# One order of work against another in an eight-core hybrid block: gate blocks, forget-gate head and the low parts of the output weights

### What is the reference?

```python
u = rmsnorm(h, pre_norm_w)                       # 1024 tokens x 1024
p = einsum('bsd,de->bse', u, w_in)               # 1024 -> 6144
lru_x, lru_gate, q, f_raw, v, hgrn_gate = split(p)
xc = causal_depthwise_conv(lru_x, conv_w, conv_b)        # 4 taps
y_lru = rg_lru(xc, w_a, b_a, w_x, b_x, lam) * silu(lru_gate)
    # r, i = sigmoid(block-diagonal 256x256 products of xc);  a = exp(-8 r softplus(-lam))
    # h[t] = a[t] h[t-1] + sqrt(1 - a[t]^2) (i xc)[t]
f = lb + (1 - lb) * sigmoid(f_raw)
o = hgrn2_chunked(silu(q), 1 - f, v, log(f))             # 8 heads, matrix state 128x128
y_hgrn = rmsnorm(o) * silu(hgrn_gate)
y = einsum('bsm,md->bsd', concat([y_lru, y_hgrn]), w_out)
h = h + rmsnorm(y, post_norm_w)
```

### What does the change do?

No product, function or transfer of the main path is added or dropped, except that `rst` comes from TensorE now. Five things change.

1. **The start.** `lower_bounds` moves ahead of the second eviction; `scaled(2)` moves ahead of the `rst` step and `conv_low(1)` behind `taps(2)`. `token_columns` no longer multiplies and reduces 128x1024 on VectorE: TensorE multiplies eight 128x128 pieces of `rstd_b` with one column of the identity (`rstd_columns`, between slab X2 and slab X3), and VectorE copies 8 columns.
2. **The gate blocks.** VectorE evicts slab 2b+5 (`scaled`) and reads the quarter ahead of both sets of taps. ScalarE loads the sigmoid table ahead of `first_tap`, and the high part that stood ahead of the table goes in between R and I of the second tile. GpSimd's low part goes behind the two `gated_input`.
3. **The head of the forget gates.** VectorE finishes head 0 (`suffix_sums`, `keys`, `decayed_keys`) ahead of the last `lru_scan`. ScalarE puts `gate_sigmoid(0)` and the high parts later. TensorE transposes the decayed keys at once, and the queries (`GT[0]`) after `state(1)`; the copy of the queries and the high part behind it move with them.
4. **Quarter 10** goes ahead of `keys_t(6)` on TensorE, and ahead of the last `suffix_sums` on VectorE.
5. **The low parts of `w_out`** are all made by VectorE, in six halves, interleaved with the reads of the last states and scores. GpSimd does none.

```diff
@@ gpsimd @@
                 for b in range(NB):
-                    low_part(e); e += 1
                     gated_input(2 * b)
                     gated_input(2 * b + 1)
+                    low_part(e); e += 1
...
-                for n, i in enumerate((3, 2)):
-
-                    pool.wait_ge(wout_high, n + 1)
-                    TT(WOl[i][:], WO[i][:], WOh[i][:], ALU.subtract).then_inc(wout_low_pool, 1)
@@ scalar @@
-                def lru_gates(i):
+                def lru_gates(i, high_between=False):
...
                     A(R[i % 2][:], mix[0][:], ACT.Sigmoid, bias=col(par, BA, i)).then_inc(r_ready, 1)
+                    if high_between:
+                        high_part()
...
+                    table(SIGMOID)
                     if not last:
                         first_tap(2 * b + 3)
-                        high_part()
-                    table(SIGMOID)
                     lru_gates(2 * b)
-                    lru_gates(2 * b + 1)
+                    lru_gates(2 * b + 1, not last)
...
                     forget_gate(2 * p)
-                    if p == 0:
-                        high_part()
-                        gate_sigmoid(0)
                     table(LOG_EXP)
                     log_f(2 * p)
-                    if p == 3:
+                    if p in (0, 3):
                         high_part()
                     hist_decay(2 * p)
                     table(SIGMOID)
+                    if p == 0:
+                        gate_sigmoid(0)
                     forget_gate(2 * p + 1)
-                    if p == 0:
-                        act.wait_ge(gate_transposed, 1)
-                        A(QO[:], mix[0][:], ACT.Copy).then_inc(queries_ready, 1)
-                    else:
+                    if p:
                         high_part()
...
                     if p == 0:
+                        act.wait_ge(gate_transposed, 1)
+                        A(QO[:], mix[0][:], ACT.Copy).then_inc(queries_ready, 1)
                         high_part()
@@ vector @@
                 scaled(0)
                 taps(0)
+                lower_bounds()
                 scaled(1)
                 taps(1)
+                scaled(2)
                 token_columns()
-                lower_bounds()
+                taps(2)
                 conv_low(1)
-                scaled(2)
-                taps(2)
...
                         if b < NB - 2:
-                            taps(2 * b + 4)
                             scaled(2 * b + 5)
                         quarter(b + 1)
                         if b < NB - 2:
+                            taps(2 * b + 4)
                             taps(2 * b + 5)
...
                 lru_scan(2 * NB - 2)
+                suffix_sums(0)
+                keys(0)
+                decayed_keys(0)
                 lru_scan(2 * NB - 1)
...
+                low_out(3, 0)
                 last_state(6)
                 scores(4)
                 last_state(7)
-                low_out(0)
+                low_out(3, 1)
+                low_out(2, 0)
+                low_out(2, 1)
                 dve.wait_ge(o2_high, 1)
                 TT(o2l[:], o2s[:], o2h[:], ALU.subtract).then_inc(o2_low, 1)
-                low_out(1)
+                low_out(1, 0)
+                low_out(1, 1)
@@ tensor @@
+                def rstd_columns():
+
+                    pe.wait_ge(rstd_ready, 2)
+                    for c in range(KD):
+                        ins = M(mix[1][:, c:c + 1], rstd_b[:, c_[c]], ident[:, 0:1], start=True, stop=True)
+                    ins.then_inc(rstd_cols_done, 1)
...
                 values(2, [0])
-                transposed(GT[0], (gate_silu_ready, 1), (factor_squared, KD))
-                values(2, [1])
-                keys_t(0, (queries_ready, 1))
-                values(2, [2, 3])
+                keys_t(0, (factor_squared, KD))
+                values(2, [1, 2, 3])
                 state(0, st0, (quarter_read, 4))
                 keys_t(1, (keys_by_token_ready, 1))
                 values(3)
                 state(1, st0, (state_read, 1))
+                transposed(GT[0], (gate_silu_ready, 1), (keys_by_token_ready, 2))
                 quarter(5)
                 slab("F", 2)
...
                 values(6, [0, 1])
+                quarter(10)
                 keys_t(6, (keys_by_token_ready, 6))
                 values(6, [2, 3])
-                quarter(10)
                 keys_t(7, (keys_by_token_ready, 7))
```

More of the change, by code:

```diff
@@ L220, in build @@
         squares_added, square_sums_done = sems("squares_added square_sums_done")
-        rstd_log, rstd_ready, rstd_diag, rstd_cols_ready = sems("rstd_log rstd_ready rstd_diag rstd_cols_ready")
+        rstd_log, rstd_ready, rstd_cols_done, rstd_cols_ready = sems("rstd_log rstd_ready rstd_cols_done rstd_cols_ready")
         piece_high, piece_low_pool, piece_low_dve = sems("piece_high piece_low_pool piece_low_dve")
@@ L250, in build @@
         y_hgrn_ready, y_hgrn_high, y_hgrn_low = sems("y_hgrn_ready y_hgrn_high y_hgrn_low")
-        wout_high, wout_low_pool, wout_low_dve, out_done = sems("wout_high wout_low_pool wout_low_dve out_done")
+        wout_high, wout_low, out_done = sems("wout_high wout_low out_done")
         out_squared, out_eps_added, out_log, out_rstd_ready = sems("out_squared out_eps_added out_log out_rstd_ready")
@@ L829, in token_columns @@
                 def token_columns():
-                    dve.wait_ge(rstd_ready, 2)
-                    dve.wait_ge(pool_step, 4)
-                    TT(chunks(GT0), chunks(rstd_b), ident[:].unsqueeze(1).to_broadcast([P, KD, P]),
-                       ALU.mult).then_inc(rstd_diag, 1)
-                    dve.wait_ge(rstd_diag, 1)
-                    V_.tensor_reduce(rst[:], chunks(GT0), mybir.AxisListType.X, ALU.add).then_inc(rstd_cols_ready, 1)
+                    dve.wait_ge(rstd_cols_done, 1)
+                    V_.tensor_copy(rst[:], mix[1][:, 0:KD]).then_inc(rstd_cols_ready, 1)
                 def values(m):
@@ L980, in _ @@
                         state(4)
-                    suffix_sums(2 * p)
-                    keys(2 * p)
-                    decayed_keys(2 * p)
+                    if p:
+                        suffix_sums(2 * p)
+                        keys(2 * p)
+                        decayed_keys(2 * p)
                     if p == 1:
@@ L1093, in last_state, with low_out @@
                     V_.tensor_copy(ST[:, h], pstate[:, (h - 6) * HALF:(h - 6) * HALF + P]).then_inc(state_read, 1)
+                def low_out(i, half):
+                    dve.wait_ge(wout_high, 4 - i)
+                    k = slice(2 * half, 2 * half + 2)
+                    TT(WOl[i][:, k], WO[i][:, k], WOh[i][:, k], ALU.subtract).then_inc(wout_low, 1)
+                low_out(3, 0)
                 last_state(6)
@@ L1097, in _ @@
                 last_state(7)
-                def low_out(half):
-                    dve.wait_ge(wout_high, 3)
-                    k = slice(2 * half, 2 * half + 2)
-                    TT(WOl[1][:, k], WO[1][:, k], WOh[1][:, k], ALU.subtract).then_inc(wout_low_dve, 1)
-                low_out(0)
+                low_out(3, 1)
+                low_out(2, 0)
+                low_out(2, 1)
                 dve.wait_ge(o2_high, 1)
                 TT(o2l[:], o2s[:], o2h[:], ALU.subtract).then_inc(o2_low, 1)
-                low_out(1)
+                low_out(1, 0)
+                low_out(1, 1)
                 dve.wait_ge(norm_ready, 1)
@@ L1301, in _ @@
                         slab("X", 2 * b + 2)
+                        if b == 0:
+                            rstd_columns()
                         slab("X", 2 * b + 3)
@@ L1325, in _ @@
                 quarter(6)
-                keys_t(2, (keys_by_token_ready, 2))
+                keys_t(2, (queries_ready, 1))
                 values(4)
@@ L1406, in _ @@
                 mean_squares()
-                pe.wait_ge(wout_low_pool, 1)
+                pe.wait_ge(wout_low, 2)
                 pe.wait_ge(y_lru_low, 1)
@@ L1416, in _ @@
                         if n == 0 and m % 4 == 0:
-                            pe.wait_ge(*((wout_low_dve, 2) if m // 4 == 3 else (wout_low_pool, 2)))
+                            pe.wait_ge(wout_low, 2 * (m // 4))
                             pe.wait_ge(y_hgrn_high, m // 4 - 1)
```

### What did one profiled run look like?

How to read it: one execution, slowest core, us unless ns; L and a number is a source line. 1 busy time by engine, 2 the same in 40 slices (tenths; PEclk the granted TensorE clock), 3 DMA queues, 4 the chain that set the end, 5 groups by cost and what they waited for, 6 DMA issues and landing times.

```text
span 457.4 us, 5768 instructions; the slowest of 8 cores (451.9 to 457.4 us)
## 1 busy us (share of the span) xinstructions
PE 423.4 (93%) x2436; PEld 371.5 (81%) x2436; DVE 253.4 (55%) x222; ACT 245.1 (54%) x224; POOL 201.2 (44%) x110
## 2 busy tenths in 40 slices
PE   4999979997999699999979999999999999995895
PEld 3787868885788599988969988999888999994684
DVE  0698886479269737406634114511254176899952
ACT  1884427964692687379366215714256554667131
POOL 2204376484558446954645540434505223009600
PEclk9989998999899899999989999999999999999898
DMA  6952221202302030430201450220502205927001
GB/s 121 289 192 92 92 93 29 111 1 92 139 0 92 26 113 1 165 112 1 92 1 14 171 185 0 92 94 2 181 2 93 92 1 182 285 109 252 1 0 46
DMA packets 7608, 41.83 MB, mean 91 GB/s; under 512 B 1184, under 2 KB 1696, under 8 KB 4128
## 3 DMA queue, kind: packets, MB, share of 16 engines
q1 hardware_dynamic: 7440, 41.47, 27.3%
q10 hardware_dynamic: 144, 0.00, 0.0%
HBM read 40.95 MB, written 0.52 MB: 91 GB/s over the span
## 4 chain that ended last, share of the span: by engine, by line
PE 50%; DVE 22%; ACT 13%; issue 8%; DMA 3%; POOL 2%; SPq 1%; DVEq 0%; ACTq 0%; POOLq 0%
PE prod L1210 17%; PE prod L1200 12%; PE mix L1252 8%; DVE HS L816 6%; PE mix L1210 5%; DVE XC L800 4%; PE prod L1392 4%; DMA I<-xT 3%; DVE WOl L1103 2%; PE mix L1277 2%; DVE HS L911 2%; POOL I L419 2%; ACT R L536 1%; ACT mix L538 1%; ACT hi L506 1%
## 5 line engine op out<-in xcount | busy, mean ns | idle before, releaser
L379 POOL TENSOR_TENSOR lo<-raw,hi 128x2048 fp32r<-128x2048 f32 x14 | 66.9, 4783 | 82.2 <-ACT hi L506 82.2
L1200 PE MATMUL prod<-xh,hi 128*128 128x512 f32 x208 | 81.5, 392 | 0.0
L1200 PE MATMUL prod<-xh,lo 128*128 128x512 f32 x208 | 81.2, 390 | 0.0
L1200 PE MATMUL prod<-xl,hi 128*128 128x512 f32 x208 | 81.2, 390 | 0.0
L1210 PE MATMUL prod<-hi,xh 128*128 128x256 f32 x256 | 73.8, 288 | 0.0
L1210 PE MATMUL prod<-hi,xl 128*128 128x256 f32 x256 | 72.9, 285 | 0.0
L1210 PE MATMUL prod<-lo,xh 128*128 128x256 f32 x256 | 72.8, 284 | 0.0
L506 ACT ACTIVATE hi<-raw 128x2048 fp32r<-128x2048 f32 x23 | 43.8, 1905 | 31.5 <-PE prod L1210 16.9
L1210 PEld LDWEIGHTS prod<-hi,xh 128*128 128x128 f32 x256 | 49.7, 194 | 0.1
L1210 PEld LDWEIGHTS prod<-hi,xl 128*128 128x128 f32 x256 | 49.7, 194 | 0.0
L1210 PEld LDWEIGHTS prod<-lo,xh 128*128 128x128 f32 x256 | 49.6, 194 | 0.0
(11 more groups left out here) (222 smaller groups left out, 878.7 us busy)
## 6 DMA issues: line engine op xcount, KB each, us to landing
raw<-pairs SPq DMA_DIRECT2D x23, 1024.0 KB, 5.0
WO<-w_out SPq DMA_DIRECT2D x4, 2048.0 KB, 10.6
raw<-gates SPq DMA_DIRECT2D x4, 512.0 KB, 5.8
XC<-xT SPq DMA_DIRECT2D x3, 512.0 KB, 13.3
I<-xT SPq DMA_DIRECT2D x2, 512.0 KB, 11.1
raw<-pairs SPq DMA_DIRECT2D x2, 256.0 KB, 9.4
R<-xT SPq DMA_DIRECT2D x2, 256.0 KB, 9.7
R<-xT SPq DMA_DIRECT2D x1, 512.0 KB, 10.5
```

What stands on the lines that cost most here:

```text
L379: TT(lo[s][:], pair_view(raw[e % RAWS]), hi[s][:], ALU.subtract).then_inc(w_low_pool, 1)
L1200: ins = M(bank(g)[:, half * HALF:(half + 1) * HALF], w[:, i % 2, k], u[:, half, k], start=(first and k == 0), stop=(last and k == KD - 1))
```

### What were the times without the change?

| | |
|---|---|
| median of 3 runs | 459.44 us |
| the profiled execution's own time | 459.17 us |
| its span, slowest core (7), first to last instruction | 457.4 us |
| spans of the other cores | 451.9 to 457.1 us |
| busy: PE, DVE, ACT, POOL | 423.4, 253.4, 245.1, 201.2 us |

### What was expected?

TensorE, busy 423.4 of 457.4 us, was taken as the bound, so only its idle and low-clock time could go. Terms -3.1 - 11.4 + 1.3 + 1.2 - 8.2 = -20.2 us gave 439.2, range 434 to 446.

### What happened to the run time?

The kernel now needs 4.2% less time.

The median of the kernel after is 440.09 us (438.65 to 440.83, 4 runs) against 459.35 us of the kernel before beside it: 0.9577 of its time, interval 0.9548 to 0.9607. That is 19.3 us less; 439.2 had been predicted, with a range of 434 to 446. In some executions the cores of one die were granted a lower clock than the rest and took longer; every ratio leaves these out, and runs are compared by their ratio to the kernel before beside them.

What follows compares the result with a forecast made beforehand.

Steps and rivals of the forecast that it cites:

- The start, -3.1: Before the first gates: earlier taps(2) saves TensorE 4.6 us, rstd_columns costs 1.5; net -3.1 us.
- The gate blocks, -11.4: Rounds 1 and 2: new orders remove idle and low clock, 5.7 us each; -11.4 us in all.
- the margins: Gate blocks: VectorE's low part of the next slabs ends 0.7 us before TensorE wants it.
- the slack of 14 us: Round 3: only GpSimd's low part for quarter 4 moves, with some 14 us of slack.
- The head, +1.3: Head of the forget gates: 5.2 us removed, new idle of 4.8 before slab F2 plus 1.7 low clock; +1.3 us.
- Quarter 10, +1.2: Around keys_t(7): net +0.7 us from waits, some 0.5 at score level 1; +1.2 us, bounds +0.5 and +2.9.
- The end, -8.2: At outputs: gaps of 5.48 and 1.05 us and one low clock of 1.7 go; -8.2 us, bounds -8.5 and -6.5.
- the three thin margins: At the end: last state 419.1 against TensorE's 419.3, o2l 426.8 against 427.3, y_hgrn 433.3 against 433.8.
- A kept stall in a gate block: Rival: a wait above 2 us stays in the gate blocks, 3 to 4 us per round; 442 to 446, chance 0.18.
- The low clock as the bound: Rival: the denser kernel is granted 0.81 clock for long spells; chance 0.03 for a loss, 0.04 for a few us.

Runs made afterwards that it cites:

- the undoing: Kernel after with part 1 undone (token_columns back on VectorE, lower_bounds behind it): 443.58 us, 0.9681 of the kernel before.
- the two halves: Kernel before with part 1 and, of part 2, only VectorE's order: 448.94 us (0.9802); or only ScalarE's and GpSimd's orders: 447.76 us (0.9772).
- part 3 alone: Kernel before with only the new order at the head of the forget gates: 460.12 us against 458.54 beside it, 1.0044.

### Why was the prediction right, and where not?

**The start, -3.1.** Right in size. `rstd_columns` is one group on core 6, eight products in 16 records:

```profile
50.84 1.84 PE L1191 MATMUL mix<-ident,rstd_b 128*128 128x1 f32 x16
```

The next instruction starts at 52.54, so it costs 1.70 us where 1.5 was taken; X2 to the gates shrank by 1.4 us for 1.3, and the undoing gives 3.2 us.

**The gate blocks, -11.4.** The orders removed both waits in rounds 1 and 2 on every core, and the margins held: VectorE's low part in round 1 ended at 112.33, 0.55 us ahead of TensorE (0.7 had been worked out). Three things were off. First, the size: measured -9.8 in the mean. I had read core 7 and taken its 5.7 us of round 1 for all cores. Core 0 before had the same two waits in round 1 and no low clock behind them:

```profile
101.01:118.84 17.83, 14.32 (x73) 11.73 (x72) 13.33 (x11) 8.58 (x7) 9.68 (x3) 1.00 0.36 98
```

17.83 us instead of core 7's 19.45; cores 0 to 5 are alike, while in round 2 all eight had the low clock. The term was right for core 7 and 1.6 us too large for six cores, 1.2 in the mean; the new wait in round 3 takes 0.4 more. Second, round 3. "In round 3 only GpSimd's low part for quarter 4 moves" left out ScalarE's high part of entry 14, which stands ahead of round 3's table and R and waits for a load; the slack of 14 us was that of GpSimd's low part. In both kernels SP starts this load when GpSimd's low part of the gate weights has freed the buffer, only 4.5 us ahead of the round's gates (5.2 on three cores of the kernel after). ScalarE could take it up 4.8 to 5.9 us later before, 5.0 to 6.9 us later now. So there was no slack to begin with, and core 5 waited 0.24 us there even in the kernel before; why the load lands later on four cores stays open. On core 6:

```profile
176.81 1.92 ACT L501 ACTIVATE hi<-raw 128x2048 fp32r<-128x2048 f32 x1 [11.35 <-DMA raw<-pairs]
178.74 1.28 ACT L483 ACT_TABLE_LOAD   x1
180.03 1.11 ACT L520 ACTIVATE R<-mix,par 128x1024 f32<-128x1024 f32 x1
```

ScalarE sat 11.35 us until the weights landed, and table and R stood behind the high part. With that high part behind R, R started at once on all cores, which shows the cause. Third, the prediction gave each wait one cause. The quarter's wait was VectorE's alone, as it said; that for R came from VectorE's late eviction and ScalarE's queue together, as the two halves showed.

**The head, +1.3.** The mechanism was right: old idle gone, 4.72 us (4.8 predicted) ahead of slab F2 on every core, released by GpSimd, caused by the high part behind the copy. Undoing that alone removed it. The size was a little low: alone +1.6 us in time, +1.7 in the stretch. The term that was mis-sized is the clock behind, 1.7 us. On core 6 the 96 matmuls of slabs F2 and F3 took 24.32 us instead of 21.76, 2.6 us more (2.2 in the mean of the cores, 2.4 with part 3 alone):

```profile
246.40:249.80 3.40, 2.02 (x5) 0.50 0.26 70
249.80:253.20 3.40, 3.40 (x10) 0.53 0.58 241
253.20:256.60 3.40, 3.40 (x16) 1.00 0.80 306
247.78:272.10 24.32, 24.32 (x96) 0.89 0.35 130
```

Cores 0, 3, 4 and 5 are like it; on cores 1, 2 and 7 the low clock was half as long.

**Quarter 10, +1.2.** Idle 1.89 us for 2.0, and the wait of 1.11 us gone, as said. Measured +1.65 by taking it back, in the whole fourth stretch. From the end of slab F3 on, where nothing else differs, it is 1.9 in the mean: 1.65 on the four cores that kept their clock behind the gap and 2.3 on the four that did not. So the clock, which I had left out of the value and put in its bound, is 0.3 of the mean. The levels of the scores are the larger miss: 0.9 us, with new waits of 0.39 and 0.19, on the cores that kept their clock, for 0.5. (My sum also had +0.7 for the two waits, where 2.0 less 1.11 is +0.9.) After the same gap core 6 kept its clock and core 7 did not:

```profile
377.64:381.34 3.70, 3.70 (x32) 1.00 0.90 319
```

```profile
374.40:378.20 3.80, 3.80 (x24) 0.61 1.01 332
```

**The end, -8.2.** Right: 8.1 us in time, 8.7 in the stretch. VectorE on core 6 after:

```profile
403.20 0.69 DVE L1083 TENSOR_TENSOR Hl<-HS,Hh 128x512 fp32r<-128x512 f32 x1 [0.26 <-ACT Hh L713]
403.81 2.29 DVE L1093 TENSOR_TENSOR WOl<-WO,WOh 128x2048 fp32r<-128x2048 f32 x1
407.61 6.68 DVE L1093 TENSOR_TENSOR WOl<-WO,WOh 128x2048 fp32r<-128x2048 f32 x3
414.21 1.22 DVE L1103 TENSOR_TENSOR o2l<-o2s,o2h 128x1024 fp32r<-128x1024 f32 x1
415.35 4.48 DVE L1093 TENSOR_TENSOR WOl<-WO,WOh 128x2048 fp32r<-128x2048 f32 x2
```

Hl takes 0.69 us where it took 8.96, and six pieces take 13.45 in all. None of the three thin margins was missed.

**The sum.** -3.2, -9.8, +1.7, +1.65 and -8.7 make -18.4 us, against -20.2. The terms were worked out on core 7, which gained 21.4 us, 1.1 of them because x landed earlier; the mean of the cores gained 18.7, 1.0 of them for that reason, and the slowest, now core 6, stands 3.1 us above core 7. That the median came out within 1 us of the forecast is thus partly luck.

**The rivals.** A kept stall in a gate block came only in round 3, under 1.3 us and without a low clock. The low clock as the bound did not come: the kernel after is denser, and no core of its profiled execution was granted 0.81 behind the start. The Trainium skill, "TensorE: Matmul & The Clock Gate", the part on the HAM clock gate, says that this level is held while three cores of a die run dense matmuls. The trace does not agree, with a core clock of 0.978 to 0.991 in the mean at 95% busy.

### What carries over to other kernels?

When an order is changed, list what stands behind each moved instruction on its engine, and ask of each who waits for it next: the one high part behind the copy cost 7.2 us, and moving one line gave them back. Read a stall's price on several cores before multiplying it, since the clock behind the same gap differs from core to core; and where two waits follow each other, look for one late instruction that feeds both before each is given a cause of its own. A gain on seven cores of eight is none if the eighth waits for a transfer.

### What did the runs show of the hardware?

- The same idle did not always bring the same clock. Counted over all 8 cores of the fourteen profiled kernels, behind the first gates of round 0: of 211 waits of 0.8 to 1.5 us none was followed by 1.2 GHz; of 24 waits of 1.9 us 11 were; of 64 of 2.1 us 40; of the 32 of 4.7 us all. Behind the 4.7 us the clock stayed low for 3.4 us in 7 cases and for 6.8 in 25. What a wait of 1.9 or 2.1 us costs beyond its length thus can't be read from one core.
- The level of 0.81 came and went with no change in the work that the traces show. Five of the fourteen kernels had it, and always on two neighbouring cores (2 and 3, or 6 and 7), within 0.2 us of each other by each core's own start. The kernel without part 1 had it on core 2 for 15 us near the end; the window below begins 1.6 us ahead of it, so its mean is 0.83:

```profile
412.50:427.00 14.50, 14.50 (x52) 0.83 0.00 0
```

- Eight float32 matmuls of one column cost 1.70 us, 0.21 each. Seven of 128 columns cost 1.56, 0.22 each. Between these two the number of columns hardly counted.
